# TensorE's expert stage: 14 of 16 unrolled experts become a hardware loop

**Profile.** How to read it: one execution, slowest core, us unless ns; L and a number is a source line. 1 busy time by engine, 2 the same in 40 slices (tenths; PEclk the granted TensorE clock), 3 DMA queues, 4 the chain that set the end, 5 groups by cost and what they waited for, 6 DMA issues and landing times.

```text
span 1714.6 us, 31985 instructions
## 1 busy us (share of the span) xinstructions
PE 1668.5 (97%) x13964; PEld 921.3 (54%) x13964; DVE 564.3 (33%) x973; ACT 343.1 (20%) x702; POOL 283.6 (17%) x237
## 2 busy tenths in 40 slices
PE   6999999999999989899999999999999999999997
PEld 3767778778888868333443343344344344344332
DVE  2797627347677685211011011011011101101101
ACT  4533222246666734100000000000000000000000
POOL 1363403000010000101211220220220221121011
PEclk9999999999999999799999999999999999999998
DMA  9446643323132144899999999999999999999993
GB/s 336 166 156 210 218 168 136 103 82 95 41 97 82 42 175 182 340 420 411 411 420 412 412 419 413 411 412 419 412 411 420 411 411 420 411 411 419 413 413 119
DMA packets 122250, 508.43 MB, mean 297 GB/s; under 512 B 13085, under 2 KB 35061, under 8 KB 72969
## 3 DMA queue, kind: packets, MB, share of 16 engines
q1 hardware_dynamic: 111856, 484.80, 70.7%
q0 software_dynamic: 9520, 21.52, 4.5%
q10 hardware_dynamic: 744, 0.15, 0.0%
HBM read 487.02 MB, written 19.42 MB: 295 GB/s over the span
## 4 chain that ended last, share of the span: by engine, by line
PE 89%; DMA 3%; DVE 3%; POOL 2%; issue 1%; ACT 1%; SPq 0%; DVEq 0%; ACTq 0%; POOLq 0%
PE banks L2172 56%; PE banks L1785 7%; PE banks L1787 7%; PE banks L1786 7%; PE banks L2015 2%; PE banks L2002 2%; PE banks L1926 2%; DMA raw_w<-in_w_down_e 2%; PE banks L1810 1%; POOL qk_swp L1678 1%; POOL qk_swp L1673 1%; DMA raw<-in_w_ada 1%; PE banks L2112 1%; PE banks L1964 1%; DVE var L1172 0%
## 5 line engine op out<-in xcount | busy, mean ns | idle before, releaser
L1785 PE MATMUL banks<-w_hi,h_hi 128*128 128x512 f32 x560 | 225.6, 403 | 3.3 <-DVE w_lo L1105 3.0
L1634 DVE TENSOR_TENSOR hid<-banks,sg 128x512 f32<-128x512 f32 x48 | 31.1, 673 | 598.7 <-PE banks L2172 598.7
L1787 PE MATMUL banks<-w_lo,h_hi 128*128 128x512 f32 x560 | 219.5, 392 | 0.0
L1786 PE MATMUL banks<-w_hi,h_lo 128*128 128x512 f32 x560 | 219.0, 391 | 0.0
L1750 POOL DMA_INDIRECT out<-yeg_c,idx_c x64 | 83.6, 1306 | 811.7 <-DVE yeg_c L1619 797.0
L1084 ACT ACTIVATE sg<-banks 128x512 f32<-128x512 f32 x48 | 25.2, 598 | 905.3 <-PE banks L2172 905.3
L2172 PE MATMUL banks<-raw_k,xe 128*32 128x512 f32 x1536 | 168.1, 592 | 0.0
L2172 PE MATMUL banks<-raw,xe 128*32 128x512 f32 x1152 | 130.1, 603 | 0.7 <-issue 0.7
L2172 PE MATMUL banks<-raw_x,xe 128*32 128x512 f32 x1152 | 126.9, 592 | 0.0
L1785 PEld LDWEIGHTS banks<-w_hi,h_hi 128*128 128x128 f32 x560 | 105.7, 189 | 35.5 <-issue 11.1
L1787 PEld LDWEIGHTS banks<-w_lo,h_hi 128*128 128x128 f32 x560 | 105.5, 188 | 23.2
(11 more groups left out here) (261 smaller groups left out, 2088.9 us busy)
## 6 DMA issues: line engine op xcount, KB each, us to landing
raw_k<-in_w_up_e SPq DMA_DIRECT2D x32, 1024.0 KB, 26.2
raw_k<-in_w_gate_e SPq DMA_DIRECT2D x32, 1024.0 KB, 25.8
raw_k<-in_w_down_e SPq DMA_DIRECT2D x32, 1024.0 KB, 26.2
raw<-in_w_in SPq DMA_DIRECT2D x26, 1024.0 KB, 6.2
raw<-in_w_gate_e SPq DMA_DIRECT2D x24, 1024.0 KB, 24.8
raw_x<-in_w_up_e SPq DMA_DIRECT2D x24, 1024.0 KB, 22.7
raw<-in_w_down_e SPq DMA_DIRECT2D x24, 1024.0 KB, 26.6
raw_x<-in_w_gate_e SPq DMA_DIRECT2D x24, 1024.0 KB, 26.5
```

Source lines behind the costliest of these rows:

```text
L1634: nc.vector.tensor_tensor(hid[:, part, :].rearrange("p (f a j) -> p f a j", j=STRIP, a=2), in_turn(bank(3 + part)), in_turn(sg[:, part, :] ...
L1785: nc.tensor.matmul(ps, hi, wh, start=first, stop=False)
L1786: nc.tensor.matmul(ps, lo, wh, start=False, stop=False)
L1787: return nc.tensor.matmul(ps, hi, wl, start=False, stop=last)
```

**Starting point.**

| what | before |
|---|---|
| median of 3 runs | 1716.19 us (1715.36 to 1716.42) |
| the profiled execution | 1716.42 us, its span 1714.6 us |
| TensorE busy with matmuls | 1668.5 us, 97% |
| TensorE busy with weight loads | 921.3 us, 54% |
| VectorE, ScalarE, GpSimd busy | 564.3, 343.1, 283.6 us |
| DMA queue of the loads (q1) | 484.80 MB, 70.7% of 16 engines |
| DMA queue of instructions (q8) | 110 packets, 1.80 MB, 0.4% |
| granted TensorE clock, mean | 0.988 |

**Task.**

```python
def expert_choice_moe(h, w_router, w_gate, w_up, w_down):
    B, N, D = h.shape
    cap = max(1, EC_CAPACITY_FACTOR * N // N_EXPERTS)     # 64 latent, 16 context tokens
    aff = jax.nn.softmax((h @ w_router).astype(jnp.float32), axis=-1)
    gates, idx = lax.top_k(aff.transpose(0, 2, 1), cap)

    def one(hb, gb, ib):
        xe = hb[ib]
        hid = jax.nn.silu(jnp.einsum('ecd,edf->ecf', xe, w_gate)) * jnp.einsum('ecd,edf->ecf', xe, w_up)
        ye = jnp.einsum('ecf,efd->ecd', hid, w_down) * gb[..., None].astype(hb.dtype)
        return jnp.zeros_like(hb).at[ib.reshape(-1)].add(ye.reshape(-1, D))

    return jax.vmap(one)(h, gates, idx)
```

**Change tried.** Experts 0 and 15 stay written out. Experts 1 to 14 become a loop of 7 turns on TensorE, with two experts, an odd and an even one, in its body. The loop's counter is a register, so the waits that depend on `e` compare with register values instead of constants; each turn but the last ends in a jump back to the body's first instruction. All other engines are as before.

```diff
-            for e in range(E):
-                expert(e, e % 2, e == 0, e == E - 1)
+            expert(0, 0, True, False)
+            with pe.Fori(1, E - 2, 2) as e:
+                expert(e, 1, False, False)
+                expert(e + 1, 0, False, False)
+            expert(E - 1, 1, False, True)
```

**Outcome.** The kernel now needs 1.8% more time.

With the loop the kernel takes 1746.55 us (median of 4 runs, 1745.41 to 1747.07) against 1716.31 us: a ratio of 1.0176, 95% interval 1.0158 to 1.0194, or 30.2 us more. The profiled execution has a span of 1744.3 us.

A forecast was written before the change was run, and what follows sets the result against it. The prediction took TensorE and the DMA engines as almost equally loaded bounds. Six jumps at 1.6 us make 9.6 us, less 5.6 us of slack is 4 us: 1716.2 + 4 = 1720 us, range 1714.5 to 1737.

The forecast's parts named there:

- Which engine is the bound, and that being late is free at first: From 713.3 us on, TensorE and DMA engines almost equally loaded; TensorE can be about 5.6 us late before the end moves.
- The size of that slack: Last expert's waits for `w_down` data, 0.91 + 1.39 + 1.39 + 1.40 + 0.55 = 5.64 us, absorb TensorE's delay.
- Register-valued waits are hidden: TensorE's sequencer, some thirty waits for each of 14 experts: mostly hidden in about 1.2 us spare issue time per chunk.
- 1.6 us for each jump: TensorE's six jumps back, each refilling instructions: estimated 1.6 us visible each, 6 x 1.6 = 9.6 us.
- SyncE's loop: Existing loop on SyncE, used as a bound: its jump fits into the 2.24 us that SyncE otherwise waits.
- running ahead: TensorE's sequencer so far ahead that each jump shows under 0.9 us; slack takes 5.4 us, 1716 us; within 0.2% 0.39.
- Full DMA queues stretch the refill: At TensorE's jumps, a refill under full queues taking 4 us instead: 24 - 5.6 = 18 us, 1735 us.

**Why the prediction was right on the direction and wrong on the size.**

The main cause of the 30.2 us is that each of the six jumps back leaves TensorE without instructions for 4.6 us (27.5 us in all), after which it runs at half clock and loses 2.1 us more (12.4 us in all); 9.4 us of this are absorbed, because the last expert no longer waits for its weights. In the trace the branch that closes the loop lasts 6.0 to 6.2 us when it is taken and 0.08 us when it is not, and at each jump one 16 KB packet of instructions ends 1.7 us before TensorE works again. That the late fetch of the jump's target is the cause was shown by one added instruction: with the loop's branch announced at the top of each turn, the same loop with the same jumps took 1715.97 us, a ratio of 1.0000 (0.9990 to 1.0010) to the kernel before, and its taken branches lasted 0.44 to 0.47 us.

- **Which engine is the bound, and that being late is free at first: held.** The prediction said that TensorE and the DMA engines are nearly balanced and that the end moves only once TensorE is late by more than the last expert's waits. With a body of four experts, and so two jumps in place of six, 14.7 us of delay in the chain became 5.2 us.
- **The size of that slack: too small.** It was put at 5.6 us, the sum of the idle times shown ahead of the last expert's groups. The expert became 9.4 us shorter. Some 1 us of the rest is that a group cut off from the next has to run to its end (1.07 us for 16 matmuls, when four such groups without a break take 3.66 us, 0.92 each). The other 2.7 us are the clock: the waits lowered it to 0.50 from 1689.1 to 1693.3 us, where two such groups took 1.94 and 1.93 us (the prediction took 1.07 us for each), and it was still 0.62 from 1693 to 1696 us, where 48 matmuls took 6.32 us in place of 5.36 us at full clock.
- **Register-valued waits are hidden: held.** With all of them and their arithmetic, but no jump, the kernel took 1715.42 us, a ratio of 0.9995 (0.9986 to 1.0005).
- **1.6 us for each jump: the step that failed.** A jump cost 4.6 + 2.1 = 6.7 us, four times as much. The figure leaned on SyncE's loop, whose jump disappears in 2.24 us of waiting. That bound says nothing of TensorE: in the trace of the kernel before, SyncE's branch itself lasts 0.05 us, with a body of 146 records, while TensorE's body is some 2560 matmul and weight-load records. Nor did running ahead help: TensorE's sequencer reached the branch only 1.8 us before the matmuls ran out.
- **Full DMA queues stretch the refill: named, but priced too low.** The worst case in the text was 4 us a jump. With the weight loads cut to an eighth the idle time was 2.1 us; with all of them it was 4.6 us. So a refill is 2.1 us of idle time here with little traffic, and the queued loads add 2.5 us.
- **The clock: left out.** Nothing in the prediction priced what follows an idle TensorE. After 4.5 to 4.7 us without work the clock fell to 0.50; after 1.9 to 2.4 us it stayed at 1.00. This is almost a third of a jump's cost.

By its own sum the forecast was 6 x 1.6 - 5.6 = 4 us. With the measured terms it is 27.5 + 12.4 - 9.4 = 30.5 us. The direction was in part luck: with the slack as measured, 1.6 us for each jump would have given 9.6 - 9.4 = 0.2 us, no change, and "slower" had a chance of only 0.55.

The runs agree on the fetch: the taken branch lasts over 6 us and a packet comes in that time, an announced branch removes the stall, and the instruction queue moved 12 packets more for six jumps. How long a body may be before its branch has to fetch is not shown by them; the branch over 146 records on SyncE lasts 0.05 us, and the one over some 2560 on TensorE over 6 us. The loop branches of SyncE, ScalarE and VectorE last 0.04 to 0.06 us, and the one that TensorE does not take 0.08 us. The 6 us of a taken one on TensorE are far above both; what counts in this loop is not the branch but what has to be fetched behind it.

**What to carry to other kernels.**

Before an unrolled stream on the engine that sets the pace is rolled into a loop with a long body, price the jump as idle time plus what the clock loses behind it (4.6 and 2.1 us here), and look at how full the DMA queues are at that moment. The length of the branch's own record showed the wait here: 6.0 to 6.2 us when the packet came late, 0.44 to 0.47 us when it came early. If the loop is wanted for the program's size, announce its branch ahead: here that made it cost nothing. Count slack as the whole time that the waiting stage would shrink by, not as the idle time printed ahead of its groups, and don't take a price from an engine that was waiting anyway.

**What the runs showed of the hardware.**

- A taken branch back over a body of some 2560 records on TensorE lasted 6.0 to 6.2 us with the DMA engines full and 3.4 to 3.9 us with them at about a fifth of their share; TensorE's array stood idle for 4.6 and 2.1 us of it. Announced ahead, the branch lasted 0.44 to 0.47 us and the array did not stop. Not taken, it lasted 0.08 us. Each of these unannounced jumps added two packets of 16 KB to the instruction queue, and TensorE worked again 1.6 to 1.8 us after the first of them had landed, whatever the traffic.
- An idle time of 4.5 to 4.7 us was followed by a granted clock of 0.50 that lasted some 3 to 6 us; the matmuls then took 1.6 to 2.9 us longer. Single idle times of 1.9 to 2.4 us between long stretches of matmuls were not followed by a lower clock. But in the last expert of the kernel before, waits of 0.9 to 1.4 us, one behind the other with 1.07 us of matmuls between them, were followed by one: the clock was 0.50 from 1689.1 to 1693.3 us.
